# Level 0 of a block inversion: its masked product moves from VectorE to GpSimd, and the subtraction that reads it moves later in the order

### What does this kernel compute?

```python
lower = jnp.where(strict, jnp.einsum('bhncd,bhnsd->bhncs', k_beta, k) * decay, 0.0)
system = lower + jnp.eye(C, dtype=lower.dtype)
rhs = jnp.concatenate([v_beta, k_beta * jnp.exp(g)[..., None]], axis=-1)
sol = lax.linalg.triangular_solve(system, rhs, left_side=True, lower=True)
```

### What does the change do?

GpSimd makes `xt[:, 0]`, ahead of `xt[:, 1:]`, in its part of K, and VectorE no longer does. The step U0 of VectorE, which reads it, moves in the list from between K and KA to directly before W0, behind the steps VT, KD, KS, QS and TR of the chunk before. The semaphores follow: `xt_ready` now counts two products a chunk, and GpSimd waits for the U0 of the chunk before. Attention steps are put between these steps as before, by the same costs; U0 has cost 0 in both lists.

```diff
@@ mix_order
-        steps += [(1.0, ("K", n)), (0.0, ("U0", n)), (0.7, ("KA", n))] * prep
+        steps += [(1.0, ("K", n)), (0.7, ("KA", n))] * prep
         steps += [(0.45, ("VT", c)), (0.45, ("KD", c)), (1.0, ("KS", c)), (0.7, ("QS", c)), (0.85, ("TR", c))] * rec
-        steps += [(0.7, ("W0", n)), (0.8, ("Y", n, 1))] * prep
+        steps += [(0.0, ("U0", n)), (0.7, ("W0", n)), (0.8, ("Y", n, 1))] * prep
@@ GpSimd
                 elif kind == "K":
                     wait(ltb_ready, n + 1)
                     wait(mask_b_made, 2)
+                    wait(u0_ready, n)
                     wait(xw_ready, NLV * (n - 1) + LVB - 1)
+                    pool.tensor_tensor(xt[:, 0], ltb[:], mask_b[:, 0].unsqueeze(1).to_broadcast([P, GH, BL]), ALU.mult).then_inc(xt_ready, 1)
                     pool.tensor_tensor(xt[:, 1:], ltb[:].unsqueeze(1).to_broadcast([P, LVB - 1, GH, BL]),
                                        mask_b[:, 1:].unsqueeze(2).to_broadcast([P, LVB - 1, GH, BL]), ALU.mult).then_inc(xt_ready, 1)
@@ VectorE
                 elif kind == "K":
                     wait(kk_ready, n + 1)
                     wait(em_ready, n + 1)
-                    wait(xt_ready, n)
+                    wait(xt_ready, 2 * n)
                     wait(xw_ready, n * NLV)
...
                     last.then_inc(ltb_ready, 1)
-                    wait(ltb_ready, n + 1)
-                    wait(mask_b_made, 2)
-                    dve.tensor_tensor(xt[:, 0], ltb[:], mask_b[:, 0].unsqueeze(1).to_broadcast([P, GH, BL]), ALU.mult).then_inc(x0_ready, 1)
...
                 elif kind == "U0":
-                    wait(x0_ready, n + 1)
+                    wait(xt_ready, 2 * n + 1)
+                    wait(mask_b_made, 2)
                     wait(u_ready, NLV * (n - 1) + LVB)
                     wait(diag_ready, 2 * n)
                     dve.tensor_tensor(WU[:, :, 1], ident_b[:].unsqueeze(1).to_broadcast([P, GH, BL]), xt[:, 0], ALU.subtract
@@ TensorE
                     if lv == 1:
-                        wait(xt_ready, n + 1)
+                        wait(xt_ready, 2 * n + 2)
```

More of the change, by code:

```diff
@@ L778, in mix @@
         xw_ready, y_copied, u_ready, u_updated = (sem(n) for n in ("xw_ready", "y_copied", "u_ready", "u_updated"))
-        x0_ready, ltb_ready, diag_ready, quarter_done, half_done, mask_b_made, zero_made = (sem(n) for n in (
-            "x0_ready", "ltb_ready", "diag_ready", "quarter_done", "half_done", "mask_b_made", "zero_made"))
+        ltb_ready, diag_ready, quarter_done, half_done, mask_b_made, zero_made = (sem(n) for n in (
+            "ltb_ready", "diag_ready", "quarter_done", "half_done", "mask_b_made", "zero_made"))
         modw_loaded, mod_ready, mod_added, bias_loaded, mod_stored, bias_zero = (sem(n) for n in (
```

### What does the profiler show before the change?

One profiled execution on the slowest core, in us unless ns is written; L12 is line 12 of the kernel. 1 busy time (PEld: TensorE's weight loads), 2 busy tenths in 40 slices (PEclk: granted clock), 3 DMA queues, 4 the chain that ended last, 5 costly groups with the idle time before them and its releaser, 6 DMA issues. The chain is left out here.

```text
span 2644.3 us, 47743 instructions
## 1 busy us (share of the span) xinstructions
PE 2378.4 (90%) x17401; PEld 1352.1 (51%) x17402; DVE 1074.6 (41%) x2320; ACT 866.1 (33%) x2224; POOL 426.2 (16%) x657
## 2 busy tenths in 40 slices
PE   5999999999958999999999999699982999999990
PEld 2444444544436666666666666355542444444440
DVE  2334343433235666666666665322226122222223
ACT  2225244252245555455555555111110111111102
POOL 1100000000020111100101000133220222222224
PEclk9999999999969999999999999899996999999995
DMA  9112112021152312221121111833320678999777
GB/s 352 37 52 80 48 60 72 30 74 32 52 163 68 97 49 75 87 62 48 64 84 65 53 36 63 316 118 112 119 95 24 177 217 275 295 311 305 234 233 284
DMA packets 168860, 331.94 MB, mean 126 GB/s; under 512 B 12155, under 2 KB 103382, under 8 KB 166502
## 3 DMA queue, kind: packets, MB, share of 16 engines
q1 hardware_dynamic: 154854, 279.11, 30.4%
q0 software_dynamic: 13824, 50.34, 7.9%
HBM read 238.17 MB, written 91.24 MB: 125 GB/s over the span
## 5 line engine op out<-in xcount | busy, mean ns | idle before, releaser
L616 PE MATMUL pV<-mod_rows_then_work,w_in_sb 128*128 128x512 f32 x768 | 340.6, 597 | 1.6 <-ACT mod_rows_then_work L340 1.6
L2001 PE MATMUL hidden_ps<-w,keys_values_then_all 128*128 x752 | 331.3, 594 | 0.0
L1387 PE MATMUL scores<-keys_values_then_all,queries 96*128 96x512 f32 (+3 forms) x640 | 300.4, 552 | 12.4 <-DMA keys_values_then_all<-v_d 12.4
L1066 ACT ACTIVATE probs<-scores,neg_max 128x512 f32<-128x512 f32 (+3 forms) x320 | 199.7, 624 | 332.7 <-DVE neg_max L1227 229.7
L616 PEld LDWEIGHTS pV<-mod_rows_then_work,w_in_sb 128*128 128x128 f32 x768 | 145.7, 192 | 176.9 <-issue 171.7
L2001 PEld LDWEIGHTS hidden_ps<-w,keys_values_then_all 128*128 128x128 f32 x752 | 143.3, 191 | 180.0 <-issue 179.9
L1588 PE MATMUL out_ps<-keys_values_then_all 128*128 128x512 f32 x512 | 226.0, 600 | 2.6 <-ACT keys_values_then_all L1531 2.6
L1392 PE MATMUL bank<-ident,probs 128*128 128x128 f32 x1088 | 182.5, 283 | 8.0 <-ACT probs L1066 7.4
L1402 PE MATMUL outT_ps<-probs_T,keys_values_then_all 128*64 128x128 f32 x2176 | 156.7, 283 | 26.1 <-issue 20.6
L1227 DVE TENSOR_REDUCE neg_max<-scores 128x1 f32<-128x512 f32 x192 | 132.0, 688 | 97.3 <-PE scores L1387 96.7
L2011 PE MATMUL expert_ps<-w_sb,keys_values_then_all 128*128 x368 | 169.8, 604 | 0.0
(11 more groups left out here) (358 smaller groups left out, 3454.7 us busy)
## 6 DMA issues: line engine op xcount, KB each, us to landing
w<-in_w_dram SPq DMA_DIRECT2D x64, 1024.0 KB, 10.6
w_sb<-in_w_dram SPq DMA_DIRECT2D x32, 1024.0 KB, 13.6
w_mod_rows<-in_w_mod_dram SPq DMA_DIRECT2D x16, 1024.0 KB, 4.9
kqv<-qkv_d SPq DMA_DIRECT2D x16, 768.0 KB, 4.4
x_in<-in_x_dram SPq DMA_DIRECT2D x16, 512.0 KB, 3.5
mod_rows_then_work<-in_w_mod_dram SPq DMA_DIRECT2D x2, 4096.0 KB, 20.5
qkv_d<-l_out SPq DMA_DIRECT2D x32, 256.0 KB, 2.3
keys_values_then_all<-y_d SPq DMA_DIRECT2D x16, 512.0 KB, 4.2
```

The source lines that it names most:

```text
L616: last = pe.matmul(pV[n % 2][:], win[:, k, QKV0 + c * P:QKV0 + (c + 1) * P], hT[:, s % 2, k, :], start=(k == 0), stop=(k == ND - 1))
L1066: act.activation(prob[:, e, 0:w].rearrange("p t k -> p (t k)"), pS[e][:, 0:w * P], ACT.Exp, scale=-1.0, bias=nmin[:, i % 2, h, b:b + 1], a ...
L1387: pe.matmul(pS[e][:, 0:w * P], qT[:, i % 2, h], kT[:, 4 * b:4 * b + w, h, :], start=True, stop=True).then_inc(s_ready, 1)
L2001: last = pe.matmul(pH[par][:], xT[par][:, k], m.w13[:, ds(slot, 1), k].rearrange("p s n -> p (s n)"), start=(k == 0), stop=(k == ND - 1))
```

### How long did it take before?

| | |
|---|---|
| median of 3 runs | 2653.09 us (2645.98 to 2660.31) |
| profiled execution, its own time | 2645.98 us |
| span of its profile | 2644.3 us |
| mean granted TensorE clock | 0.96 |
| busy over the span: PE / DVE / ACT / POOL | 90% / 41% / 33% / 16% |
| 1000 to 1200 us, in the mix stage: PE / DVE / ACT / POOL busy | 187.10 / 126.94 / 103.69 / 19.76 us |
| 1200 to 1400 us, in the mix stage: PE / DVE / ACT / POOL busy | 190.51 / 129.99 / 105.94 / 23.72 us |

### What happened to the run time?

New time over old: 1.0051, so slower.

| | before | changed |
|---|---|---|
| median | 2653.52 us (2645.98 to 2662.11, 13 runs) | 2667.34 us (2661.16 to 2679.62, 13 runs) |
| ratio | | 1.0051, 95% interval 1.0037 to 1.0066 |
| profiled execution, its own time | 2645.98 us | 2683.02 us |
| span of its profile | 2644.3 us | 2681.3 us |
| mean granted TensorE clock | 0.960 | 0.948 |

The changed kernel is slower by 13.8 us, or 0.51%. Its profiled execution lies above all its timed runs, and that of the kernel before is the fastest of its 13, so the two traces show more than the 13.8 us: the spans differ by 37.0 us. On record are 15 further executions of the changed kernel (median 2668.99 us) and 29 of the kernel before (median 2652.74 us). All 28 of the changed kernel average 2668.0 us, and these 29 average 2653.0 us: 15.0 us, with a standard error of 1.4 us.

The account below looks back on a forecast made before the run. It took TensorE, nearly always busy in the mix stage, as the bound: 12.7 us of new waits at W0 less about 4 us given back, +8.7 us on 2653.1, gives 2661.8 us. Range 2651 to 2673 us, 8 times in 10.

Parts of the forecast that it names:

- Bottleneck and mechanism: Mix stage: TensorE is nearly always busy, so only its waits count; U0, now directly ahead of W0, makes it wait there.
- the move to GpSimd: Level 0 product at K: costs GpSimd 0.3 to 0.4 us, delays the masks of levels 1 to 4, costs no time.
- The size of the wait: TensorE at W0, waiting for U0: mean 0.85 us over the 15 chunks with a recurrence ahead of W0, +12.7 us.
- The two sampled chunks: W0 begun at 1233.60 and at 1457.78 us: TensorE would wait 1.2 us at the first and 0.5 us at the other.
- What comes back: VectorE's burst at K 0.58 us shorter, probs_T copies sooner: about 4 of TensorE's 20.6 us of waits before outT_ps go.
- The net of the waits: Whole kernel: waits added at W0 less waits saved before outT_ps, net +8.7 us, about 0.3%.
- a change of under 0.5%: Whole kernel: time counted as the same by the 0.5% bound, chance 0.53; slower 0.37, faster 0.10.
- The strongest other way: W0: nothing given back and nearly every chunk pays 1.2 us, +18 us, 2671 us; no chance of its own given.

### Why was the prediction right, and which of its terms were mis-sized?

**The main cause.** The change costs 13.8 us (2667.3 against 2653.5 us) because the subtraction U0 stands on VectorE directly before its reader W0 on TensorE, and behind attention work that TensorE has only just fed. TensorE, the bottleneck of this stage, then stops at W0: 18.2 us over 15 of 16 chunks, where it never waited for U0 before. The clock granted to TensorE also falls a little, from a mean of 0.9561 over 29 executions to 0.9536 over 28, worth up to 7.1 us. With only the move made, the kernel was slower by 0.66% (0.44 to 0.88%) and waited 18.0 us there; with only the product on GpSimd and U0 in its old place, the time was that of before (ratio 1.0004, 0.9987 to 1.0022).

**Bottleneck and mechanism: right.** The prediction said that only TensorE's waits count, that moving the product to GpSimd costs nothing, and that U0 would be ready 0.5 to 1.2 us after TensorE wants it. At the two chunks from which it took these numbers, TensorE waited 0.47 and 1.25 us. For the move to GpSimd it gave 0.3 to 0.4 us of GpSimd's time a chunk; the two products there take 0.454 + 1.268 us, 0.35 us more than the one of 1.372 us before.

**The size of the wait: too small.** It took 0.85 us for 15 chunks, 12.7 us; the trace has 18.2 us. A slip in its sum hardly counts: 1234.58 + 0.285 is 1234.87 and not 1234.8, so the first wait reads 1.27 us and the total 13.2 us. The two sampled chunks were of one kind. At chunks 0, 3 and 5 the softmax weights of a query tile are ahead of U0 on VectorE, and at chunks 3 and 5 these wait 1.9 us for ScalarE (0.7 us at chunk 0); TensorE waited 1.97, 2.33 and 2.32 us, 6.6 us in all. The other 12 waits average 11.6 / 12 = 0.97 us, and one chunk (2) had none. Chunk 0 had been left out of the count as having no recurrence ahead of it, but it has attention ahead of it. The rows were in the trace of before: at chunk 3 the softmax weights ended at 965.66 us, which with U0 is 2.25 us behind W0's start at 963.70.

**What comes back: about right in size at the place named, and for one reason, not two.** TensorE's waits ahead of the product with the values went from 20.6 to 16.0 us, 4.6 us where 4 were said. The prediction put part of this down to VectorE and ScalarE catching up while TensorE waits at W0. The runs say otherwise: with U0 late at three chunks only, a third of the waits, these waits were nearly as low, 16.4 us; with the product left on VectorE they were 18.6 us in spite of the full waits at W0, and with only the product moved 19.2 us. So the shorter burst of VectorE at the key products gives back nearly all of it: 1.4 us with the product taken out alone, 2.0 with U0 alone, 4.2 with both and few waits at W0, 4.6 with both and all of them. Eight of these waits, one at each of eight chunks, are 0.2 us shorter in every kernel whose VectorE has no such product (1.84 us became 1.64 us at one, 1.58 us became 1.37 us at another), and unchanged where only U0 moved. Smaller waits shrank beside it: between W0 of chunk 1 and of chunk 15 TensorE waited 16.2 us at W0 and was idle only 8.3 us longer, so about 8 us came back in all. In the kernel with only the move made, with the same waits at W0, it was 4.3 us. Why the changed kernel has more is not shown; its profiled execution also had more time at a low clock, which may be why.

**The clock: not in the sum.** Behind the long wait of chunk 3 the granted clock read 0.86 over 24 us in all three kernels that have this wait and 1.00 in all three that do not, 3.4 us each time, with a stretch of 0.50, which is 1.2 of 2.4 GHz. In the changed kernel TensorE had been busy for 2.16 us of the 4 from 970 to 974 us, and its wait ended at 974.49. The Trainium skill says in "TensorE: Matmul & The Clock Gate", section "What's actually happening", that the clock of the array is set by how busy it has recently been; the six traces agree at this chunk. Behind the equally long wait of chunk 5 the clock fell in one of three such kernels, so a long wait does not always bring it. In the average of the timed executions the time lost to the clock (span x (1 - clock)) is 7.1 us above that of before, with a standard error of 1.6 us; this is an upper estimate, as it counts time in which TensorE would have been idle anyway. With U0 put early at chunks 3 and 5, which takes their two long waits away, it is 4.3 us, and with U0 in its old place and the product on GpSimd 1.3 us.

**The total.** The net of the waits was forecast as +8.7 us; from chunk 1 to chunk 15 TensorE's idle time rose by 8.3 us, but as 16.2 less 8 and not as 12.7 less 4, so two terms were too small by about the same amount and the net came out by luck. Chunk 0 adds at most its 2.0 us. The term that was missing is the clock. Over 28 executions of the changed kernel and 29 of the one before the means differ by 15.0 us: 7.9 us in span x clock, where the waits show, and 7.1 us in span x (1 - clock). By this split, which is rough, the waits are about half of the loss and the lower clock up to the other half. The forecast of 2662 us was 5 us low, inside its range of 2651 to 2673 us. It called a change of under 0.5% the likeliest case, with slower at 0.37. The measured 0.51% (0.37 to 0.66%), or 0.57% by the larger set of executions, lies at that bound, and the intervals do not settle on which side. The strongest other way, 1.2 us at nearly every chunk, is what the average of the 15 waits came to (18.2 / 15 = 1.21 us); only the part about nothing coming back was not so.

**Where the loss sits.** With U0 put early at chunks 0, 3 and 5, the kernel was 7.4 us slower than before (ratio 1.0028, 1.0013 to 1.0044); with U0 late at these three alone, 5.1 us (1.0014, 0.9998 to 1.0031). Both kernels kept the 2.0 us wait of chunk 0: with no recurrence steps there, the early place of U0 is the late one, behind the same softmax weights. What chunks 3 and 5 cost depends on what stands beside them: 3 to 5 us with the other U0 early, and 6 to 8 us with them late (2660.1 against 2667.3 us, or 2668.3 us over all 28 executions). Chunk 0 and the ordinary chunks cost the 7.4 us that are left. Left open: why the clock fell at some other places (to 0.79 over 1180 to 1196 us of the changed kernel, for one); the kernel without a wait at W0 shows 0.79 over 1168 to 1176 us as well. The changed kernel's profiled execution has 37 us more than that of before. Of these, 13.0 us are more busy time of TensorE between chunk 1 and chunk 15, where the kernel with only the move made, with the same waits, has 3.5 us; this is not to be read as an effect of the change.

### What carries over to other kernels?

On an engine that works in order, an operation is ready not when its inputs are but when everything ahead of it is. A small operation that feeds the bottleneck belongs early, ahead of anything that waits for the bottleneck's latest output or for a third engine. Before moving such an operation down a list, look in the trace at what stands ahead of the new place in every iteration, not in two, when a second stream is woven in at another period. And where new waits come into a stretch in which TensorE was nearly always busy, compare the granted clock over many executions: here it took up to as much as the waits themselves, and a single profile of each kernel did not show it.

### What did the runs show of the hardware that was not expected?

In the kernel with the product on GpSimd and the subtraction U0 in its old place, U0 mostly starts just behind GpSimd's first product, while the second one runs. Instructions of U0 in that kernel (min/median/max ns), and its timeline at chunk 3:

```profile
L1163 DVE TENSOR_TENSOR W_U_blocks<-block_ident,X_transposed x16: 280/557/1346, 786.2 to 1613.2; 128x128 f32<-128x128 f32 x16
...
957.40 1.27 POOL L975 TENSOR_TENSOR X_transposed<-A_blocks,block_masks 128x512 f32<-128x512 f32 x1
957.66 1.16 DVE L1163 TENSOR_TENSOR W_U_blocks<-block_ident,X_transposed 128x128 f32<-128x128 f32 x1
```

An operation that takes 282 ns alone took 1160 ns and ended at 958.82, 0.15 us after GpSimd's at 958.67. At all 12 chunks where it starts while GpSimd's product runs it ends about 0.15 us after that, whether it began 0.1 or 0.9 us into it, so it does not run at half speed beside GpSimd but waits for it; at the 4 others it takes 0.28 to 0.29 us. The kernel before shows it too: 6 of its 16 subtractions end 0.15 us after GpSimd's product and take up to 1245 ns. The Trainium skill says in "SBUF — State Buffer", section "SBUF: two separate sides", that VectorE with two inputs in SBUF and GpSimd reading SBUF hold a shared pair of ports in turn, each for a whole instruction; this trace agrees, with 280 ns clear of GpSimd's product and up to 1346 ns on it. It cost nothing that can be measured here (ratio 1.0004), since VectorE is not the bottleneck.
